# A finer task list for the order of the first phase: each ScalarE step a task, with other durations

## The edit

The logarithm and exponential of `rs`, `kvss`, `qss` and `yr`, and the three steps of `gate`, become tasks of their own, so that `schedule()` can place others between them. A second step depends on the first with the lag that otherwise holds between engines. Nearly all durations are lowered, and the due-time spacing of slices, `STEP`, goes from 57 to 54. One semaphore that counted all gate steps becomes three. The instructions are the same.

```diff
 WORK = {
-    ("P", "kvss"): 0.22, ("P", "qss"): 0.44, ("P", "qh"): 0.44, ("P", "sc"): 0.22, ("P", "pv"): 0.44, ...
-    ("A", "sq"): 1.05, ("A", "rs"): 1.45, ("A", "kv"): 0.62, ("A", "ql"): 0.62, ("A", "kvss"): 1.45, ("A", "qss"): 1.45, ("A", "qs"): 0.62,
-    ("A", "gate"): 2.2, ("A", "sc"): 0.6, ("A", "yr"): 1.5, ("A", "eb"): 1.0, ("A", "sins"): 2.8, ("A", "late"): 7.0,
-    ("V", "h"): 1.0, ("V", "kr"): 2.2, ("V", "ks"): 0.72, ("V", "vs"): 0.72, ("V", "kvn"): 0.76, ("V", "qn"): 1.5, ("V", "qh"): 0.72,
-    ("V", "sg"): 0.72, ("V", "rsum"): 1.45, ("V", "y"): 0.6, ("V", "ind"): 4.5, ("V", "ebr"): 0.7, ("V", "b"): 1.4, ("V", "rope"): 4.6,
-    ("G", "sc"): 1.45, ("G", "yq"): 1.4, ("G", "vp1"): 4.0, ("G", "ebm"): 5.4,
+    ("P", "kvss"): 0.216, ("P", "qss"): 0.432, ("P", "qh"): 0.432, ("P", "sc"): 0.31, ("P", "pv"): 0.432, ...
+    ("A", "sq"): 0.946, ("A", "rs"): 0.56, ("A", "rsx"): 0.536, ("A", "kv"): 0.477, ("A", "ql"): 0.477, ("A", "kvss"): 0.56, ("A", "kvssx"): 0.536,
+    ("A", "qss"): 0.56, ("A", "qssx"): 0.536, ("A", "qs"): 0.477, ("A", "gate"): 0.477, ("A", "gateln"): 0.62, ("A", "gatex"): 0.536,
+    ("A", "sc"): 0.477, ("A", "yr"): 0.536, ("A", "yrx"): 0.536, ("A", "eb"): 1.0, ("A", "sins"): 2.8, ("A", "late"): 7.0,
+    ("V", "h"): 0.66, ("V", "kr"): 2.3, ("V", "ks"): 0.6, ("V", "vs"): 0.71, ("V", "kvn"): 0.66, ("V", "qn"): 1.33, ("V", "qh"): 0.6,
+    ("V", "sg"): 0.6, ("V", "rsum"): 1.43, ("V", "y"): 0.34, ("V", "ind"): 4.5, ("V", "ebr"): 0.7, ("V", "b"): 1.4, ("V", "rope"): 4.6,
+    ("G", "sc"): 1.23, ("G", "yq"): 1.22, ("G", "vp1"): 4.0, ("G", "ebm"): 5.4,
...
-    STEP = 57.0
+    STEP = 54.0
...
+    def add_second(entry, step, due, before=None):
+
+        first = ("A", entry) if before is None else before
+        add("A", (entry[0] + step,) + entry[1:], due, [first])
+        stepped.add((second(entry, step), first))
...
             add("A", ("rs", n), at(w + 0.13), [("P", ("ss", n)), ("V", ("h", n - 1, 7)) if n else None])
+            add_second(("rs", n), "x", at(w + 0.13))
...
-            add("A", g, at(f) + 2, [("P", g), ("V", ("sg",) + gate_no(c - 2)[1:]) if c >= 2 else None, ("A", gate_no(c - 1)) if c else None])
-            add("V", ("sg",) + g[1:], at(f) + 4, [("A", g), ...])
+            add("A", g, at(f) + 2, [("P", g), ("V", ("sg",) + gate_no(c - 2)[1:]) if c >= 2 else None, second(gate_no(c - 1), "ln") if c else None])
+            add_second(g, "ln", at(f) + 2)
+            add_second(g, "x", at(f) + 2, second(g, "ln"))
+            add("V", ("sg",) + g[1:], at(f) + 4, [second(g, "x"), ...])
...
-            ready[k] = max([t] + [done[d] + (lag if d[0] != k[0] else 0.0) for d in after])
+            ready[k] = max([t] + [done[d] + (lag if d[0] != k[0] or (k, d) in stepped else 0.0) for d in after])
...
-                    T = GT[c % 2]
-                    e.activation(out=T[:], in_=bank_of(*en), func=AF.Exp, scale=-1.0).then_inc(s_gact, 1)
-                    q.wait_ge(s_gact, 3 * c + 1)
-                    e.activation(out=T[:], in_=T[:], func=AF.Ln, bias=ONEC[:, 0:1]).then_inc(s_gact, 1)
-                    q.wait_ge(s_gact, 3 * c + 2)
-                    e.activation(out=T[:], in_=T[:], func=AF.Exp, scale=-1.0).then_inc(s_gact, 1)
+                    e.activation(out=GT[c % 2][:], in_=bank_of(*en), func=AF.Exp, scale=-1.0).then_inc(s_gexp, 1)
+                elif k == "gateln":
...
+                    q.wait_ge(s_gexp, c + 1)
+                    e.activation(out=T[:], in_=T[:], func=AF.Ln, bias=ONEC[:, 0:1]).then_inc(s_gln, 1)
+                elif k == "gatex":
...
+                    q.wait_ge(s_gln, c + 1)
+                    e.activation(out=T[:], in_=T[:], func=AF.Exp, scale=-1.0).then_inc(s_gsig, 1)
```

More of the change, by code:

```diff
@@ L84, in schedule @@
     NB = max(1, NT // 4)
-    STEP = 57.0
+    STEP = 54.0
     tasks, frees = {}, {}
+    stepped = set()
     def add(eng, entry, due, after, at=0.0):
@@ L95, in gate_no, with second @@
         return ("gate", c // 8, c % 8)
+    def second(entry, step):
+        return ("A", (entry[0] + step,) + entry[1:])
+    def add_second(entry, step, due, before=None):
+        first = ("A", entry) if before is None else before
+        add("A", (entry[0] + step,) + entry[1:], due, [first])
+        stepped.add((second(entry, step), first))
     def D(name):
@@ L110, in schedule @@
         add("S", ("late",), 74, [("A", ("late",))])
-        add("A", ("late",), 72, [("V", ("rope", b)) for b in range(1, NB)] + [("A", ("rs", 0))])
+        add("A", ("late",), 72, [("V", ("rope", b)) for b in range(1, NB)] + [("A", ("rsx", 0))])
     for t in range(2):
@@ L118, in schedule @@
     for t in range(2):
-        add("A", ("eb", t), 20 + t, [("V", ("ebr", 7 * t + 6)), ("A", ("rs", 0))])
+        add("A", ("eb", t), 20 + t, [("V", ("ebr", 7 * t + 6)), ("A", ("rsx", 0))])
     add("G", ("ebm",), 30, [("A", ("eb", 1))])
@@ L148, in schedule @@
             for kc in range(8):
-                add("V", ("h", n, kc), at(w + 0.15 + (0.0 if first else 0.035 * kc)), [("A", ("rs", n)), ("V", ("h", n, kc - 1)) if kc else None] + buf)
+                add("V", ("h", n, kc), at(w + 0.15 + (0.0 if first else 0.035 * kc)), [("A", ("rsx", n)), ("V", ("h", n, kc - 1)) if kc else None] + buf)
         if final:
@@ L182, in schedule @@
                     add("A", b, at(f) + 2, [("P", b)])
-                    add("V", ("kvn", n), at(f) + 4, [("A", ("kvss", n)), late if n >= 4 else None])
+                    add("V", ("kvn", n), at(f) + 4, [("A", ("kvssx", n)), late if n >= 4 else None])
                     frees[b] = ("V", ("kvn", n))
@@ L194, in schedule @@
                 add("A", b, at(f) + 1, [("P", b)] + ([("V", ("kvn" if prev[0] == "kvss" else "qn", prev[1]))] if prev else []))
+                add_second(b, "x", at(f) + 1)
                 frees[b] = ("A", b)
@@ L200, in schedule @@
                 if b[2] == 1:
-                    add("V", ("qn", j), at(f) + 5, [("A", ("qss", j)), ("P", ("qh", j - 1, 7)) if j else None])
+                    add("V", ("qn", j), at(f) + 5, [("A", ("qssx", j)), ("P", ("qh", j - 1, 7)) if j else None])
                     latents.append(("P", ("qss", j)))
@@ L223, in schedule @@
             add("P", g, at(f), [("V", ("h", 2 * g[1], 7)), D("w3g"), ("P", gate_no(c - 1)) if c else ("P", ("eb", 13))])
-            add("A", g, at(f) + 2, [("P", g), ("V", ("sg",) + gate_no(c - 2)[1:]) if c >= 2 else None, ("A", gate_no(c - 1)) if c else None])
-            add("V", ("sg",) + g[1:], at(f) + 4, [("A", g), ("S", ("g", g[1] - 2, g[2] // 4)) if g[1] >= 2 else None])
+            add("A", g, at(f) + 2, [("P", g), ("V", ("sg",) + gate_no(c - 2)[1:]) if c >= 2 else None, second(gate_no(c - 1), "ln") if c else None])
+            add_second(g, "ln", at(f) + 2)
+            add_second(g, "x", at(f) + 2, second(g, "ln"))
+            add("V", ("sg",) + g[1:], at(f) + 4, [second(g, "x"), ("S", ("g", g[1] - 2, g[2] // 4)) if g[1] >= 2 else None])
             if n == 3:
@@ L253, in schedule @@
                     prev = ((pr - 1) // 4, (pr - 1) % 4) if pr else None
-                    add("A", ("yr", jc, i), at(f) + 7, [("V", ("rsum", jc, i, 1)), ("A", ("yr",) + prev) if pr else None])
-                    add("G", ("yq", jc, i), at(f) + 9, [("A", ("yr", jc, i)), ("V", ("y",) + prev) if pr else None])
+                    add("A", ("yr", jc, i), at(f) + 7, [("V", ("rsum", jc, i, 1)), ("A", ("yrx",) + prev) if pr else None])
+                    add_second(("yr", jc, i), "x", at(f) + 7)
+                    add("G", ("yq", jc, i), at(f) + 9, [("A", ("yrx", jc, i)), ("V", ("y",) + prev) if pr else None])
                     add("V", ("y", jc, i), at(f) + 12, [("G", ("yq", jc, i)), ("V", ("sg", jc, 7))])
@@ L528, in build @@
         s_qd = [sem("q%d_stored" % i) for i in range(3)]
-        s_gact = sem("gate_act_step")
+        s_gexp = sem("gate_exp_made")
+        s_gln = sem("gate_ln_made")
+        s_gsig = sem("gate_sigmoid_made")
         s_pp = sem("window_probs_made")
@@ L1222, in act_prog @@
                     e.activation(out=RS[:], in_=bank_of("ss", n), func=AF.Ln, bias=EPSC[:, 0:1], scale=1.0 / D_MODEL).then_inc(free_sem("ss", n), 1)
+                elif k == "rsx":
+                    n = en[1]
                     q.wait_ge(free_sem("ss", n), freed("ss", n))
@@ L1243, in act_prog @@
                     e.activation(out=RS2[:], in_=bank_of(*en), func=AF.Ln, bias=EPSC[:, 0:1], scale=1.0 / (128 if k == "kvss" else 256)).then_inc(free_sem(*en), 1)
+                elif k in ("kvssx", "qssx"):
+                    en = (k[:-1],) + en[1:]
                     q.wait_ge(free_sem(*en), freed(*en))
@@ L1258, in act_prog @@
                         q.wait_ge(free_sem(*pv), freed(*pv))
+                    e.activation(out=GT[c % 2][:], in_=bank_of(*en), func=AF.Exp, scale=-1.0).then_inc(s_gexp, 1)
+                elif k == "gateln":
+                    c = 8 * en[1] + en[2]
                     T = GT[c % 2]
```

(16 more changed lines are left out.)

## What the kernel has to compute

```python
for layer in range(DEPTH):
    h = rmsnorm(x, norm_gain[layer])
    proj = h @ w_in[layer]                      # 1024 -> 2208
    q_lat, kv_lat, k_rope, q_s, k_s, v_s, gate = jnp.split(proj, offs, axis=-1)
    o_a = mla_group(q_lat, kv_lat, k_rope, ...)   # rmsnorm of both latents, 8 heads, causal
    o_b = swa_group(q_s, k_s, v_s, ...)           # window of 128 keys, bias, sinks, softmax
    y = jnp.concatenate([o_a, o_b], axis=-1) * jax.nn.silu(gate)
    x = x + y @ w_out[layer]
return rmsnorm(x, final_norm)
```

## Where the time went without the edit

| | before |
|---|---|
| median of 3 runs (lowest to highest) | 1607.37 us (1599.32 to 1607.78) |
| span of the profiled execution, slowest core | 1603.7 us |
| spans of the 8 cores | 1591.8 to 1603.7 us |
| mean granted TensorE clock | 0.978 to 0.982 |
| TensorE matmul busy | 1468.5 us (92%) |
| ScalarE busy | 1385.9 us (86%) |
| VectorE busy | 884.8 us (55%) |
| GpSimd busy | 316.4 us (20%) |

### Its profile

The page is one execution under the profiler, slowest core; times in us unless marked ns, Lnnn a source line. Parts: engine busy times, 40 slices in busy tenths (PEclk is TensorE's granted clock), DMA queues, the critical chain, the costliest instruction groups (busy, mean ns, idle before and its releaser), DMA issues.

```text
span 1603.7 us, 56014 instructions; the slowest of 8 cores (1591.8 to 1603.7 us)
## 1 busy us (share of the span) xinstructions
PE 1468.5 (92%) x22931; PEld 738.9 (46%) x22978; DVE 884.8 (55%) x1184; ACT 1385.9 (86%) x1946; POOL 316.4 (20%) x295
## 2 busy tenths in 40 slices
PE   3889999999996899999999999999999999998993
PEld 1334444444432454455555444455544454454541
DVE  6868878877967552213554122464222356566657
ACT  3588888787774899999999999999999988898992
POOL 1224454445565110000110000011000010000000
PEclk9999999999997999999999999999999999999997
DMA  7963345335215311221122222211222031334444
GB/s 184 209 202 100 111 142 155 94 91 157 71 47 124 99 42 48 92 70 62 50 55 65 74 78 62 64 43 42 78 87 78 29 88 32 130 126 155 138 155 158
DMA packets 43961, 155.95 MB, mean 97 GB/s; under 512 B 5568, under 2 KB 7232, under 8 KB 41408
## 3 DMA queue, kind: packets, MB, share of 16 engines
q1 hardware_dynamic: 41696, 144.90, 28.7%
q0 software_dynamic: 2016, 7.47, 3.1%
HBM read 106.86 MB, written 52.95 MB: 100 GB/s over the span
## 4 chain that ended last, share of the span: by engine, by line
PE 74%; DVE 9%; issue 7%; ACT 6%; DMA 2%; POOL 1%; DVEq 0%; SPq 0%; POOLq 0%; ACTq 0%
PE psx L1128 26%; PE psx L974 13%; PE psx L1154 12%; PE psx L1170 6%; PE psx L1107 5%; ACT pt L1302 5%; PE psx L1024 2%; PE psx L1035 2%; DVE rc L1563 1%; PE psx L987 1%; PE psx L1045 1%; PE psx L1004 1%; PE psx L1091 1%; PE psx L1085 1%; DVE ob L1525 1%
## 5 line engine op out<-in xcount | busy, mean ns | idle before, releaser
L1302 ACT ACTIVATE pt<-psx 128x512 bf16<-128x512 f32 (+2 forms) x1306 | 1001.7, 898 | 54.2 <-PE psx L1128 50.3
L1128 PE MATMUL psx<-qr,kt 128*32 128x512 bf16 (+3 forms) x9216 | 744.4, 365 | 17.8 <-ACT pt L1302 9.9
L1128 PEld LDWEIGHTS psx<-qr,kt 128*32 128x32 bf16 x9216 | 300.7, 95 | 345.4 <-issue 239.2
L1154 PE MATMUL psx<-pt,vp 128*32 128x512 bf16 (+3 forms) x4608 | 340.0, 362 | 5.1 <-issue 3.5
L1509 DVE TENSOR_TENSOR rr<-psx,xo 128x512 f32<-128x512 f32 x128 | 88.0, 690 | 371.8 <-PE psx L1107 370.7
L1170 PE MATMUL psx<-pt,vp 128*32 128x512 bf16 (+3 forms) x2304 | 226.8, 363 | 2.1 <-issue 2.1
L1668 POOL TENSOR_TENSOR ps<-px,eb 128x512 bf16<-128x512 f32 x128 | 169.6, 1344 | 178.2 <-ACT px L1271 153.2
L1693 POOL COPY swp<-rc 64x512 f32<-64x512 f32 x31 | 19.5, 628 | 910.2 <-DVE rc L1548 910.2
L1107 PE MATMUL psx<-wo,g 128*32 128x512 bf16 x1792 | 156.2, 383 | 14.3 <-DVE g L1536 6.7
L1154 PEld LDWEIGHTS psx<-pt,vp 128*32 128x32 bf16 x4608 | 137.3, 96 | 65.0 <-issue 9.5
L974 PE MATMUL psx<-ho,w3g 128*128 128x512 bf16 x499 | 119.4, 383 | 5.6 <-DVE qst L1435 3.9
(11 more groups left out here) (140 smaller groups left out, 1599.1 us busy)
## 6 DMA issues: line engine op xcount, KB each, us to landing
xt<-xt SPq DMA_DIRECT2D x15, 2048.0 KB, 10.6
xo<-x_own SPq DMA_DIRECT2D x32, 512.0 KB, 4.3
r_spill<-rr SPq DMA_DIRECT2D x32, 512.0 KB, 3.1
xo<-r_spill SPq DMA_DIRECT2D x32, 512.0 KB, 4.3
out<-ob SPq DMA_DIRECT2D x32, 512.0 KB, 2.9
q_spill<-qst SPq DMA_DIRECT2D x32, 256.0 KB, 4.2
g_spill<-sg SPq DMA_DIRECT2D x16, 512.0 KB, 3.9
qr<-q_spill SPq DMA_DIRECT2D x32, 256.0 KB, 3.5
```

Of the source, the lines that this page charges most:

```text
L1128: m = e.matmul(PSX[rows, o:o + 512 - c0], lhsT=KT[hh][:, k0:k0 + 32], rhs=QR[m_ % 4][:, hh, c0:512], start=True, stop=not (diag and t == 0))
L1154: m = e.matmul(bank(VB)[32 * c:32 * c + 32, c0:512], lhsT=VP[:, kbs[t], 2 * hh, 32 * half:32 * half + 32], rhs=PT[(2 * d + hh) % 5][:, t, ...
L1302: m = e.activation(out=PT[k % 5][:, part, 0:w], in_=src, func=AF.Exp)
```

## A guess before measuring

The prediction took TensorE to bound the first phase, with only its idle time to win: 1607.4 us less 5 for better-placed readers and 2 at the phase's end, about 1600 us, range 1588 to 1612.

## Timing with the edit

The edit hardly moved the run time (+0.47%).

| | before | after |
|---|---|---|
| median | 1605.69 us | 1612.53 us |
| ratio to before, 95% interval | | 1.0047 (1.0031 to 1.0063) |
| profiled execution, slowest core | 1603.7 us | 1610.1 us |
| first matmul of the second phase, that core | 505.0 us | 514.0 us |
| the same, median of 8 cores | 504.3 us | 512.3 us |

Slower by 0.47%, which is 7.5 us of 1605.7; the interval leaves out 1. The second phase took as long as before: on the median core 1092.0 us before, 1092.6 after. All of the loss lies ahead of it.

A forecast was written before the change was run, and what follows sets the result against it.

The forecast's parts named there:

- TensorE sets the pace and only its idle time can be won: First phase, about 505 of 1604 us: TensorE busy 59.42 of 60 us, 55.73 in a poorer stretch; its work stays.
- Splitting the chains is worth little by itself: ScalarE in the first phase: gaps near 0.09 us per gate step get filled, but about 9 of 60 us are free already.
- Durations nearer to the real ones should place the readers better: Steady part of first phase: TensorE's waits for VectorE's query-head reader (6.9 us) and behind window sums (1.3 us) shrink; 5 us off.
- The end of the phase brings 2 us: First phase's end, hanging on the window chain through GpSimd: better interleaving may bring 2 us, GpSimd's work unchanged.
- The strongest way to a slower kernel: End of first phase: new due times leave four window blocks at about 3 us, about 1615 us; slower by over 0.5%: 0.15.

## Looking back

### Why the prediction was wrong

**The main cause.** The changed kernel is slower because its list plans two VectorE instructions, `h` and `y`, too short. The first phase is ordered by a list that knows one duration for each task. The new list gives VectorE's normalization `h` 0.66 us and its gating product `y` 0.34 us, the times between starts where nothing disturbs. In the changed kernel's trace, 36 of 96 `h` between 120 and 460 us overlap a GpSimd multiply and take 1.24 us on average, up to 1.85, where the other 60 take 0.74; of 24 `y`, 16 do and take 1.38 us where the others take 0.42. That is 0.50 us for 36 `h` and 0.96 us for 16 `y`, some 5.6 us of VectorE's time in each of the six slices that the list does not have. So VectorE runs late against the list in every slice, and TensorE, which the list had packed tight behind it, waits in order.

The size was measured twice. With only these two numbers put back (1.0 and 0.6) the kernel took 0.9961 of before, where the change took 1.0047: 13.8 us. With the rest of VectorE's row old in both, the two numbers were worth 12.0 us (0.9953 against 1.0028), while the rest of the row was worth 1.3 us where they were old and 3.1 us where they were new, both inside the intervals. The stretching itself stays when they are put back (37 `h` and 8 `y` took over 0.8 us, against 26 and 16); but 16 `h` and 4 `y` in a slice then have 6.5 us more in the list, and that covers it. The changed kernel's 7.5 us of loss are what is left when the gain of the rest is taken off: the split alone gained 5.1 us, and the whole change with VectorE's old row 7.5 us.

The table shows it slice by slice. "List" and "chip" are us per slice, from one slice's last query head to the next's, averaged over four slices, in the list and in the traces. "Lost" is the time less TensorE's groups at their undisturbed spacing (0.216 us for a matmul of 128x512), worked out from the traces, median of 8 cores; its level depends on what is taken for the smaller matmuls, and it is meant for comparing the rows.

| kernel | list | chip | lost to 120 us | lost 120 to 460 | lost 460 to phase end | ratio to before |
|---|---|---|---|---|---|---|
| before | 55.97 | 55.59 | 42.8 | 21.6 | 16.1 | 1 |
| the change | 53.59 | 56.37 | 47.3 | 25.9 | 15.3 | 1.0047 |
| the change, h and y old | 53.83 | 54.07 | 44.4 | 12.7 | 15.2 | 0.9961 |
| the change, all of VectorE old | 55.17 | 54.59 | 47.0 | 13.9 | 15.6 | 0.9953 |
| the change, VectorE old but for h and y | 53.59 | 55.97 | 48.2 | 22.1 | 16.0 | 1.0028 |
| before, split tasks | 54.57 | 55.12 | 43.5 | 17.7 | 16.0 | 0.9968 |
| before, all of VectorE new | 54.33 | 56.96 | 52.0 | 30.2 | 21.9 | 1.0166 |

Where `h` and `y` stand at 1.0 and 0.6, the chip keeps the list's pace within 0.6 us per slice. Where they stand at 0.66 and 0.34, it falls 2.4 to 2.8 us behind in every slice. With GpSimd's window product (the multiply by the bias factors, which is most of its multiplies) replaced by a fill, the changed kernel's own list, `h` and `y` still at 0.66 and 0.34, ran at 53.86 us per slice for the 53.59 promised: without most of the multiplies beside them, the short durations hold.

Point by point:

- *TensorE sets the pace and only its idle time can be won.* Held: the second phase did not move, and the times follow TensorE's lost time. But how much idle time there was to win was read too large: the trace of core 6, from which the prediction took its rows, lacks 47 of 22,978 matmul records. The poorer stretch of 60 us, with TensorE busy 55.73 us, holds some of them: cores 1 and 3, which have all records, show 57.55 and 58.17 us there. The kernel before from 120 to 460 us, core 3 and then core 6:

```profile
120.00:460.00 340.00, 328.65 (x1902) 145.40 (x1901) 277.59 (x385) 276.90 (x454) 172.01 (x127) 0.99 0.35 113
```

```profile
120.00:460.00 340.00, 325.04 (x1867) 145.63 (x1902) 279.00 (x386) 276.81 (x453) 169.50 (x126) 0.99 0.36 111
```

- *Splitting the chains is worth little by itself.* Missed: alone it gained 5.1 us (0.9968). The prediction read 0.09 us of idle time ahead of a step, but a step that depends on the one before it starts 0.69 us after that one's start, where an independent one starts 0.48 us after it, so 0.2 us a step was there to fill. ScalarE had time to spare, and TensorE lost 3.9 us less from 120 to 460 us. That this is because banks and norms come back sooner is likely and was not shown by a run of its own.
- *Durations nearer to the real ones should place the readers better: 5 us off.* This is the step that failed. The new durations were nearer to an undisturbed instruction, not to the one that runs beside GpSimd. In place of 5 us off, VectorE's new row put some 15 us on (1.0047 against 0.9953), of which `h` and `y` alone make 13.8 us. The trace of before could have shown it: from 60 to 460 us its `h` takes 936 to 980 ns on average, against 0.66 in the diff, and its timeline has `h` at 0.74 and at 1.7 us.

```profile
L1356 DVE SCALAR_TENSOR_TENSOR ho<-xt,cpack,rs 128x512 bf16<-128x512 f32 x56 | 52.7, 980 | 1.7 <-PE psx L974 1.1 <-ACT rs L1224 0.4
...
L1356 DVE SCALAR_TENSOR_TENSOR hx<-xt,cpack,rs 128x512 bf16<-128x512 f32 x56 | 50.7, 936 | 1.4 <-ACT rs L1224 1.3
```

- *The end of the phase brings 2 us.* About 0.8 us came (16.1 to 15.3 us lost).
- *The strongest way to a slower kernel is window blocks left to the end, 1615 us.* The measured 1612.5 us is near this by luck, for the way was another: the end lost 0.8 us less, and the loss was in the steady slices (4.3 us) and ahead of 120 us (4.5 us). Nor does the figure come out of its terms: four blocks at 3 us are 12 us, which make 1612 from the forecast of 1600 us and 1619 from the 1607.4 of before.

**What stays open.** The 4.5 us ahead of 120 us. With `h` and `y` put back 2.9 of them return, with the whole row put back 0.3, and the new row alone in the kernel before loses 9.2 us there. But within one execution the cores differ there by 4 to 10 us, and no run took that stretch apart. The other new durations and STEP 54 were not tried alone; together they cost nothing, for with VectorE's row old they and the split gave 0.9953, where the split alone gave 0.9968. How much of the 13.8 us is `h` and how much `y` was not tried. And with GpSimd's product replaced by a fill both orders came out equal (0.9939 and 0.9930), not the changed one ahead.

The Trainium skill, "SBUF — State Buffer", section "SBUF: two separate sides", says that VectorE and GpSimd share a pair of ports under an exclusive lock, that a VectorE instruction with two SBUF inputs takes it only against a GpSimd one that reads SBUF, and that the loser waits for the whole instruction. The traces agree. `h` and `y` read two SBUF tensors and are stretched. The instruction `qst`, which reads a query head's bank and so has one input in PSUM, took 0.68 to 0.69 us in all 48 cases of the changed kernel, 19 of them beside a GpSimd multiply. With the fill, which reads nothing, 16 of 16 `h` and 8 of 8 `y` beside it kept 0.75 and 0.43 us. And the waiting ends with the other's instruction: each of the 26 `h` that took over 0.8 us in the changed kernel ended 0.55 us after a GpSimd multiply did, each of the 16 such `y` 0.28 us after one; the ten `h` that had started before the multiply kept 0.74 us.

### What to carry to other kernels

A list that orders engines statically must be given what an instruction costs beside its neighbours, not its best time: look for a second value in the timeline (0.74 and 1.7 us here) before believing the first, and start from the mean. Here 1.0 us was enough for an `h` that is shown with 0.93 to 1.08 us on average; nothing between 0.66 and 1.0 was tried. A duration too long cost little: `h` and `y` at their old values lengthened the list by 0.24 us per slice. Too short, they cost a stall in every slice, since an engine that works in order cannot go around it. Hold a list's promised period against the trace's: 53.6 against 56.4 us told here that durations were wrong. And before trusting small idle times, count the matmul records against the weight loads.

### What the runs showed of the hardware

- `h` and `y`, which read two tensors in SBUF, and GpSimd's multiply of 128x512 make each other wait, and the one that starts second pays. The stretched `h` took 1.00 to 1.85 us in the changed kernel. The multiply takes 1.22 us between starts where nothing disturbs, and took up to 1.85 us in the kernel before where an `h` had started first.
- A GpSimd fill of 128x512 bf16 took 0.53 us and stretched none of the 24 `h` and `y` beside it.
- ScalarE's activation of 128x512 out of PSUM shows as 0.59 us, but the next one starts 0.48 us after its start, and one that depends on it 0.69 us after. The split can gain this 0.2 us wherever another step is at hand.
- The trace can lack matmul records on single cores (43 or 47 of 22,978 on two of the eight), and then shows idle time that was not there: 325.04 us busy of 340, against 328.65 on a complete core.
